# Building the one-hot matrices of the PEER gate spreading on VectorE alone, four tokens at a time

## The chip, the cores and the metric

One core of a Trainium2 chip runs the whole kernel. The metric is the device time of one launch in microseconds (us); a time is compared as the median of several runs. Engines are called as in the profile: PE is TensorE (PEld its weight loads), DVE is VectorE, ACT is ScalarE, POOL is GpSimd, SP is SyncE, which here only issues DMAs.

## What is computed

One layer of a hybrid decoder for 528 prompt and 8 sample tokens: RWKV time mixing and differential attention, a merge, and then the PEER mixer, in which the change lies. For each token and each of 8 heads PEER picks 16 experts out of 128 x 128, each named by two keys, and weights them with a gate:

```python
e1 = jnp.take_along_axis(i1, ci // PEER_TOPK, axis=-1)
e2 = jnp.take_along_axis(i2, ci % PEER_TOPK, axis=-1)
idx = e1 * N_KEYS + e2
gate = jax.nn.softmax(sc, axis=-1)
hid = jnp.einsum('td,thkd->thk', xb, u_tab[ib])
hid = jax.nn.gelu(hid, approximate=False) * gb
out = jnp.einsum('thk,thkd->td', hid, v_tab[ib])
```

For 392 of the 520 tokens the kernel runs all experts densely, and so needs for each token the 128 x 128 matrix of its gates, zero where an expert was not picked.

## The kernel before, in words

The stages run one after the other, each in a block of its own; a block ends when all its engines are through. `peer_choose` ends with the tile `eT` of 128 partitions (8 heads x 16 picks) x 3 x 392 tokens: first key, second key and gate of each pick. `peer_spread` makes the gate matrices out of it, `split_columns` splits the activations, `peer_experts` runs the experts for some 1,230 us, and `store_rows` writes the result.

`peer_spread` makes one token's matrix by one fp32 product (two PE records a token): `A` (128 picks x 128 keys) has a one where the first key of the pick is, `B` has the gate of the pick where its second key is, and `A` transposed times `B` is the matrix of gates. `c["iota"]` holds 0 to 127 in every partition, and `A` and `B` are comparisons with it. The matrices go to one of four places in PSUM (`pm`, two tokens each), from there by a copy of ACT into the tiles `M` (keys x tokens), and from there by SP's queue to DRAM, in four stores: tokens 0 to 135, 136 to 263, 264 to 359 (these into `scratch_gates`) and 360 to 391 (into `scratch_last`), which `SPREAD` lists. The third piece uses the tile of the first again, and the fourth that of the second, so ACT waits for their stores there. SP waits for all four stores at the end of its part, so the next stage begins only when the last one has landed.

The stage before the change is a loop of 49 turns of 8 tokens (`TB` 8), in four groups of two (`TS` 2), on all engines. Within a turn:

- DVE copies the turn's columns of `eT` into `et` (L2177), builds all eight `B` (L2185, each a comparison and a product with two per-partition operands) and the two `A` of group 2 (L2184, one per-partition operand).
- POOL copies the first keys into `e1` (L2160), does one tiny addition for each of its groups (L2166), and builds the four `A` of groups 1 and 3 (L2169).
- ACT builds the two `A` of group 0 of the next turn, by an absolute value and a clipped difference (L2135, L2137), and then copies the four groups out of PSUM (L2150).
- PE (L2122) waits in each group for the builders and for the place in PSUM.

All queues are in order. The semaphores `hot`, `first_hot` and `near` tell PE of the builders, `done` tells them and ACT of PE, `out` tells PE of ACT, and `ready` tells SP that a piece is complete in `M`.

Of the kernel before, what the change touches and what calls it, by code (L numbers as in the profile page):

```python
# [17 lines left out]
ALU = mybir.AluOpType  # L18
ACT = mybir.ActivationFunctionType
AX = mybir.AxisListType  # L20

P = 128
# [8 lines left out]
DT = TQ - SPARSE  # L31
# [13 lines left out]
PH, TOPK, KEYS = 8, 16, 128  # L45
# [72 lines left out]
def sc(nc):  # L118
    return nc.scalar.activation
# [1105 lines left out]
def attend_prompt(nc, ins, c, proj, v_tok, oT, past, rows_out):  # L1225
# [5 lines left out]
    with Stage(nc, "att") as s:  # L1231
        dist = s.sb("dist", [P, WM])
        S = [[s.sb(f"S{b}{e}", [P, WM]) for e in range(2)] for b in range(2)]
        A = s.sb("A", [P, WM])
        AT = s.sb("AT", [P, TT, P])
# [31 lines left out]
        def _(pe):  # L1267
# [15 lines left out]
            for n, (h, i) in enumerate(steps):  # L1283
# [3 lines left out]
                for j, w in blocks(i):  # L1287
                    last = nc.tensor.transpose(pT[0:w, j, :], A[:, j * P:j * P + w], c["ident"][:, :])
                last.then_inc(turned, 1)
# [33 lines left out]
        def _(dve):  # L1323
# [16 lines left out]
            for n, (h, i) in enumerate(steps):  # L1340
# [4 lines left out]
                if n:  # L1345
                    dve.wait_ge(turned, n)
                chain(nc.vector.tensor_scalar(A[:, 0:w], x[1][:, 0:w], q[:, 1, 3:4], None, ALU.mult))
                nc.vector.scalar_tensor_tensor(out=A[:, 0:w], in0=x[0][:, 0:w], scalar=q[:, 0, 2:3], in1=A[:, 0:w],
                                               op0=ALU.mult, op1=ALU.add).then_inc(mixed, 1)
# [251 lines left out]
def merge_branches(nc, ins, c, mix, gates, gscr, xT, mixed):  # L1601
# [6 lines left out]
    NT = 2 * KD  # L1608
    A = [m if m < 2 else 2 * m for m in range(KD)]
    B = [m + 2 if m < 2 else 2 * m + 1 for m in range(KD)]  # L1610
    O = [NT + j for j in range(KD)]
    with Stage(nc, "close") as s:
# [40 lines left out]
        def _(pe):  # L1653
# [11 lines left out]
            def recurrent(m):  # L1665
                pe.wait_ge(lows, m + 1)
                if m == 0:
                    pe.wait_ge(ylow, RB)
                tile(A[m], m, (yh, yl), 0, RB)

            def attended(m):
                if m == 0:
                    pe.wait_ge(ylow, KD)
                tile(B[m], m, (yh, yl), RB, KD)

# [40 lines left out]
        def _(act):  # L1716
            def split(n):
                b = n % 2
                act.wait_ge(loaded[b], 32 * (n // 2 + 1))
                if n >= 2:  # L1720
                    act.wait_ge(done, (B[n - 2] if n - 2 < KD else O[n - 2 - KD]) + 1)
                sc(nc)(wh[b][:, :, :], wt[b][:, :, :], ACT.Copy).then_inc(highs, 1)
# [38 lines left out]
        def _(dve):  # L1761
# [16 lines left out]
            def attended(m):  # L1778
                dve.wait_ge(done, B[m] + 1)
                v.tensor_tensor(halves(t[:, :]), acc[B[m] % 3][:, :, 0:H], halves(gates[:, KD + m, :]), ALU.mult).then_inc(taken, 1)  # L1780
                dve.wait_ge(taken, B[m] + 1)
                v.tensor_tensor(mixed[:, m, :], mixed[:, m, :], t[:, :], ALU.add).then_inc(mixd, 1)
                dve.wait_ge(mixd, m + 1)
# [80 lines left out]
SPREAD = [(0, P + DEC), (P + DEC, P), (2 * P + DEC, 96), (360, 32)]  # L1864
TAIL = SPREAD[-1][1]
TS = 2
TB = 8
# [208 lines left out]
def peer_spread(nc, c, eT, mscr, mlast):  # L2076

    NG = TB // TS
    with Stage(nc, "spread") as s:
        M = [s.sb(f"M{b}", [P, KEYS, P + DEC]) for b in range(2)]
        end = M[1][:, :, :].rearrange("p e t -> p (e t)")[:, 0:KEYS * TAIL].rearrange("p (e t) -> p e t", t=TAIL)
        place = [M[0], M[1], M[0], end]
        et = s.sb("et", [P, 3, TB])
        e1 = s.sb("e1", [P, 1, TB])
        e1used = s.sb("e1used", [P, NG])
        A = [s.sb(f"A{g}", [P, TS, KEYS]) for g in range(NG)]  # L2090
        B = [s.sb(f"B{g}", [P, TS, KEYS]) for g in range(NG)]
        pm = [s.ps(f"pm{g}", [P, 4, KEYS])[:, 0:TS, :] for g in range(NG)]
        far = s.sb("far", [P, TS, KEYS])
        estep, e1step, hot, first_hot, ready, farstep, near = (
            s.sem(n) for n in ("estep", "e1step", "hot", "first_hot", "ready", "farstep", "near"))
        done, out = ([s.sem(f"{n}{g}") for g in range(NG)] for n in ("done", "out"))
        stored = [s.sem(f"stored{b}") for b in range(2)]
        blk = s.block()

        @blk.sync  # L2100
        def _(sp):
            for n, (t0, w) in enumerate(SPREAD):
                sp.wait_ge(ready, n + 1)
                where = mscr[:, :, t0:t0 + w] if n + 1 < len(SPREAD) else mlast
                sp.dma_start(where, place[n][:, :, 0:w]).then_inc(stored[n % 2], 16)
            for b in range(2):
                sp.wait_ge(stored[b], 16 * len(SPREAD[b::2]))

        @blk.tensor
        def _(pe):  # L2110
            for g in range(NG):
                pe.sem_inc(done[g], 1)
            with pe.Fori(0, DT // TB) as i:
                for g in range(NG):
                    pe.wait_ge(hot, i * NG + (g + 2))
                    if g == 0:
                        pe.wait_ge(near, i + 1)
                    if g % 2:
                        pe.wait_ge(first_hot, i * (NG // 2) + (g // 2 + 2))
                    pe.wait_ge(out[g], i + 1)  # L2120
                    for t in range(TS):
                        last = nc.tensor.matmul(pm[g][:, t, :], A[g][:, t, :], B[g][:, t, :], start=True, stop=True)  # L2122
                    last.then_inc(done[g], 1)

        @blk.scalar
        def _(act):
            for g in range(NG):
                act.sem_inc(out[g], 1)

            keys1 = eT[:, :, :].rearrange("p q t -> p (q t)")  # L2130

            def first_matrices(i):

                for t in range(TS):
                    sc(nc)(far[:, t, :], c["iota"][:, :], ACT.Abs, bias=keys1[:, bass.ds(i * TB + t, 1)], scale=-1.0).then_inc(farstep, 1)  # L2135
                act.wait_ge(farstep, i * TS + TS)
                sc(nc)(A[0][:, :, :], far[:, :, :], ACT.Relu, bias=c["ones"][:, 0:1], scale=-1.0).then_inc(near, 1)  # L2137

            first_matrices(0)
            for n, (t0, w) in enumerate(SPREAD):  # L2140
                if n >= 2:
                    act.wait_ge(stored[n % 2], 16 * (n // 2))
                with act.Fori(t0 // TB, (t0 + w) // TB) as i:
                    act.wait_ge(near, i + 1)
                    act.wait_ge(done[0], i + 2)
                    first_matrices(i + 1)
                    for g in range(NG):
                        act.wait_ge(done[g], i + 2)
                        at = bass.ds(i * TB + (g * TS - t0), TS)
                        sc(nc)(place[n][:, :, at].rearrange("p e t -> p t e"), pm[g][:, :, :], ACT.Copy).then_inc(out[g], 1)  # L2150
                for g in range(NG):
                    act.wait_ge(out[g], (t0 + w) // TB + 1)
                act.sem_inc(ready, 1)

        @blk.gpsimd
        def _(pool):
            pool.sem_inc(first_hot, 1)
            with pool.Fori(0, DT // TB) as i:
                pool.wait_ge(first_hot, i * (NG // 2) + 1)
                nc.gpsimd.tensor_copy(e1[:, :, :], eT[:, 0:1, bass.ds(i * TB, TB)]).then_inc(e1step, 1)  # L2160
                for g in range(1, NG, 2):
                    if g == 1:
                        pool.wait_ge(e1step, i + 1)

                    pool.wait_ge(done[g], i + 1)
                    nc.gpsimd.tensor_tensor(e1used[:, g:g + 1], c["iota"][:, 0:1], c["iota"][:, 0:1], ALU.add)  # L2166
                    for t in range(TS):
                        q = g * TS + t
                        last = nc.gpsimd.tensor_scalar(A[g][:, t, :], c["iota"][:, :], e1[:, 0, q:q + 1], None, ALU.is_equal)  # L2169
                    last.then_inc(first_hot, 1)  # L2170

        @blk.vector
        def _(dve):
            dve.sem_inc(hot, 1)
            with dve.Fori(0, DT // TB) as i:
                dve.wait_ge(hot, i * NG + 1)
                nc.vector.tensor_copy(et[:, :, :], eT[:, :, bass.ds(i * TB, TB)]).then_inc(estep, 1)  # L2177
                dve.wait_ge(estep, i + 1)
                for g in range(NG):
                    dve.wait_ge(done[g], i + 1)  # L2180
                    for t in range(TS):
                        q = g * TS + t
                        if g % 2 == 0 and g > 0:
                            nc.vector.tensor_scalar(A[g][:, t, :], c["iota"][:, :], et[:, 0, q:q + 1], None, ALU.is_equal)  # L2184
                        last = nc.vector.tensor_scalar(B[g][:, t, :], c["iota"][:, :], et[:, 1, q:q + 1], et[:, 2, q:q + 1],  # L2185
                                                       ALU.is_equal, ALU.mult)
                    last.then_inc(hot, 1)


def peer_experts(nc, ins, c, xh, xl, mscr, mlast, acc, xs, ys, rows_of, gate_of, spare):  # L2190
# [444 lines left out]
```

## Time and profile before

| | |
|---|---|
| median of 3 runs | 2730.26 us (2728.03 to 2732.02) |
| the profiled execution | 2726.09 us, of which the span from the first to the last instruction is 2724.7 us |
| busy share of the span | PE 85%, PEld 78%, DVE 67%, POOL 35%, ACT 29% |
| spreading, first to last instruction of its builders and copies | 1305.3 to 1460.4 us |
| its last store landed | 1480.7 us |
| experts and the stages behind it | 1481.5 us to the end |

A line "idle before" in a view gives the time in which the engine stood before the instructions of this group, and who released it. Durations of instructions of one engine overlap by a little, since the next one starts before the last one is written; so the time that a row of them takes is read from starts, not from the sum of durations. In a view in order of time, neighbours of one kind are merged into one line, whose second column is the time from the start of the first to the end of the last.

### The profile page before, as it was taken

What the parts mean: (1) busy time and instruction counts of PE and PEld (TensorE: products, weight loads), DVE (VectorE), ACT (ScalarE), POOL (GpSimd) and SP (SyncE); (2) the same over time, 40 slices, a digit from 0 to 9 for tenths busy, and PEclk for the clock granted to TensorE, in tenths of its full rate; (3) what the DMA queues carried; (4) which work ended last, traced back from release to release, by engine and by line L of the source; (5) the groups of instructions that cost most, each with busy time, mean ns of one, the idle gap of its engine ahead of it and who ended that gap; (6) DMA issues with size and microseconds to landing.
All of it is one profiled execution on the core that took longest, in us unless ns stands there. A gap on an engine that the chain in (4) does not pass through costs nothing. (4 is left out here: it accounts for less than half of the span.)

```text
span 2724.7 us, 48183 instructions
## 1 busy us (share of the span) xinstructions
PE 2319.4 (85%) x17291; PEld 2119.5 (78%) x17291; DVE 1818.2 (67%) x3727; ACT 794.6 (29%) x1413; POOL 959.9 (35%) x962
## 2 busy tenths in 40 slices
PE   2999888698879889900784999999999999999998
PEld 2999777575624778800563999999999999999998
DVE  3561555544483635999894678777786777777776
ACT  2322111122321311100895332333323333233331
POOL 2000000000022000323895555656555555565652
PEclk8999888896578999955897999999999999999999
DMA  2233000223084412100089776676776767767661
GB/s 67 70 97 104 6 3 3 63 69 95 22 260 151 148 39 72 54 0 0 0 207 235 290 261 245 244 267 238 261 250 211 259 230 257 243 243 258 237 241 53
DMA packets 239323, 412.40 MB, mean 151 GB/s; under 512 B 46981, under 2 KB 172352, under 8 KB 221921
## 3 DMA queue, kind: packets, MB, share of 16 engines
q1 hardware_dynamic: 196961, 259.74, 29.8%
q0 software_dynamic: 42240, 151.03, 15.7%
q8 instruction: 77, 1.26, 0.2%
q14 instruction: 45, 0.37, 0.0%
HBM read 375.07 MB, written 35.65 MB: 151 GB/s over the span
## 5 line engine op out<-in xcount | busy, mean ns | idle before, releaser
L2437 DVE TENSOR_TENSOR experts_G<-experts_G,experts_M 128x392 f32<-128x392 f32 x128 | 197.3, 1541 | 295.8 <-ACT experts_G L2354 295.8
L2309 PE MATMUL experts_pV<-experts_GH,experts_VH 128*128 128x392 f32 x1024 | 369.4, 361 | 0.0
L2298 PE MATMUL experts_pH<-keep_xh,experts_UH 128*128 128x392 f32 x1024 | 351.0, 343 | 0.0
L2298 PE MATMUL experts_pH<-keep_xl,experts_UH 128*128 128x392 f32 x1024 | 349.0, 341 | 0.0
L2298 PE MATMUL experts_pH<-keep_xh,experts_UL 128*128 128x392 f32 x1024 | 348.2, 340 | 0.0
L2309 PE MATMUL experts_pV<-experts_GH,experts_VL 128*128 128x392 f32 x1024 | 348.1, 340 | 0.0
L2309 PE MATMUL experts_pV<-experts_GL,experts_VH 128*128 128x392 f32 x1024 | 348.0, 340 | 0.0
L2402 POOL TENSOR_TENSOR experts_VL<-experts_V,experts_VH 128x2048 fp32r<-128x2048 f32 x64 | 294.4, 4600 | 127.0 <-ACT experts_VH L2348 126.8
L2441 DVE TENSOR_TENSOR keep_xT<-experts_pV,keep_xT 128x392 f32<-128x392 f32 x512 | 264.1, 549 | 6.2 <-PE experts_pV L2309 6.2
L1260 POOL IOTA att_dist<- 128x528 f32 x1 | 0.6, 571 | 627.7 <-POOLq L73 627.7
L2342 ACT ACTIVATE experts_UH<-experts_pU 128x512 fp32r<-128x512 f32 x256 | 151.9, 594 | 217.7 <-PE experts_pU L2288 217.7
L2354 ACT ACTIVATE experts_G<-experts_pH 128x392 f32<-128x392 f32 x128 | 63.7, 498 | 464.8 <-PE experts_pH L2298 464.8
L2309 PEld LDWEIGHTS experts_pV<-experts_GL,experts_VH 128*128 128x128 f32 x1024 | 193.3, 189 | 0.0
L2309 PEld LDWEIGHTS experts_pV<-experts_GH,experts_VH 128*128 128x128 f32 x1024 | 192.8, 188 | 0.0
L2298 PEld LDWEIGHTS experts_pH<-keep_xh,experts_UL 128*128 128x128 f32 x1024 | 192.8, 188 | 0.0
L2298 PEld LDWEIGHTS experts_pH<-keep_xh,experts_UH 128*128 128x128 f32 x1024 | 192.6, 188 | 0.0
L2298 PEld LDWEIGHTS experts_pH<-keep_xl,experts_UH 128*128 128x128 f32 x1024 | 192.5, 188 | 0.0
L2309 PEld LDWEIGHTS experts_pV<-experts_GH,experts_VL 128*128 128x128 f32 x1024 | 192.2, 188 | 0.0
L2431 DVE TENSOR_TENSOR experts_UL<-experts_pU,experts_UH 128x512 fp32r<-128x512 f32 x256 | 173.4, 678 | 9.4 <-ACT experts_UH L2342 9.2
L2288 PE MATMUL experts_pU<-keep_ident,experts_U 128*128 128x128 f32 x1024 | 155.4, 276 | 12.5 <-DMA experts_U<-in_peer_u 7.8
L2398 POOL TENSOR_TENSOR experts_GL<-experts_G,experts_GH 128x392 fp32r<-128x392 f32 x128 | 152.0, 1208 | 0.0
L2122 PE MATMUL spread_pm<-spread_B,spread_A 128*128 128x128 f32 x784 | 124.2, 296 | 32.1 <-POOL spread_A L2169 24.6
(423 smaller groups left out, 4915.8 us busy)
## 6 DMA issues: line engine op xcount, KB each, us to landing
experts_U<-in_peer_u SPq DMA_DIRECT2D x64, 1024.0 KB, 7.5
experts_V<-in_peer_v SPq DMA_DIRECT2D x64, 1024.0 KB, 6.9
experts_M<-scratch_gates SPq DMA_DIRECT2D x64, 360.0 KB
keep_K<-in_cache_k SPq DMA_DIRECT2D x64, 256.0 KB, 3.5
keep_V<-in_cache_v POOLq DMA_DIRECT2D x64, 256.0 KB, 3.9
front_w<-in_w_in SPq DMA_DIRECT2D x30, 512.0 KB, 3.9
scratch_gates<-spread_M SPq DMA_DIRECT2D x1, 8704.0 KB, 35.6
pick_w<-in_peer_wq SPq DMA_DIRECT2D x16, 512.0 KB, 4.1
```

Source lines behind the costliest of these rows:

```text
L1260: nc.gpsimd.iota(dist[:, :], pattern=[[-1, WM]], base=META + 3 * P, channel_multiplier=1, allow_small_or_imprecise_dtypes=True).then_inc(b ...
L2122: last = nc.tensor.matmul(pm[g][:, t, :], A[g][:, t, :], B[g][:, t, :], start=True, stop=True)
L2288: last = nc.tensor.transpose(pU[a][:, k, :], U[q.b][:, e, (4 * a + k) * P:(4 * a + k + 1) * P], c["ident"][:, :])
L2298: last = nc.tensor.matmul(pH[e][:, 0:DT], u[e][:, k, :], x[:, k, :], start=(k == 0 and n == 0), stop=(k == KD - 1 and n == 2))
L2309: last = nc.tensor.matmul(pV[n % 4][:, 0:DT], l, r, start=(t == 0), stop=(t == 5))
L2342: sc(nc)(UH[e][:, 4 * a:4 * a + 4, :], pU[a][:, :, :], ACT.Copy).then_inc(u_hi, 1)
L2354: sc(nc)(G[e][:, :], pH[e][:, 0:DT], ACT.Gelu).then_inc(gelued, 1)
L2398: nc.gpsimd.tensor_tensor(GL[q.b][:, e, :], G[e][:, :], GH[q.b][:, e, :].bitcast(F32), ALU.subtract).then_inc(g_lo, 1)
L2402: nc.gpsimd.tensor_tensor(VL[q.b][:, :, :], V[q.b][:, :, :], VH[q.b][:, :, :].bitcast(F32), ALU.subtract).then_inc(v_lo, 1)
L2431: nc.vector.tensor_tensor(UL[e][:, 4 * a:4 * a + 4, :], pU[a][:, :, :], UH[e][:, 4 * a:4 * a + 4, :].bitcast(F32), ALU.subtract).then_inc( ...
L2437: nc.vector.tensor_tensor(G[e][:, :], G[e][:, :], M[q.b][:, e, :], ALU.mult).then_inc(gated, 1)
L2441: nc.vector.tensor_tensor(acc[:, n, 0:DT], pV[n % 4][:, 0:DT], acc[:, n, 0:DT], ALU.add).then_inc(added, 1)
```

## The change

POOL and ACT build nothing any more. DVE builds the `A` of four tokens by one instruction, a `tensor_tensor` comparison of the first keys (each repeated along 128 columns) with `iota` (repeated for the four tokens), 128 x 512 in all, and then four `B`, as before but straight from `eT`. `A` and `B` are rings of three such units. The loops are written out: 98 units of four tokens. PE waits once a unit for `second`, and per group of two tokens for `out`; ACT waits per group for `done` and copies. SP waits for `out` itself. The tokens, the products, the four stores and the four places in PSUM are the same.

```diff
-    NG = TB // TS
+    NG = 4
+    TB = 4
+    NU = DT // TB
+    RING = 3
...
-                sp.wait_ge(ready, n + 1)
+                sp.wait_ge(out, 2 * ((t0 + w) // TB))
...
+            for u in range(NU):
+                pe.wait_ge(second, u + 1)
+                for g in range(2):
+                    v = 2 * u + g
+                    if v >= NG:
+                        pe.wait_ge(out, v - NG + 1)
+                    for t in range(2):
+                        last = nc.tensor.matmul(pm[v % NG][:, t, :], A[u % RING][:, 2 * g + t, :], B[u % RING][:, 2 * g + t, :],
+                                                start=True, stop=True)
+                    last.then_inc(done, 1)
...
-            def first_matrices(i):
-
-                for t in range(TS):
-                    sc(nc)(far[:, t, :], c["iota"][:, :], ACT.Abs, bias=keys1[:, bass.ds(i * TB + t, 1)], scale=-1.0).then_inc(farstep, 1)
-                act.wait_ge(farstep, i * TS + TS)
-                sc(nc)(A[0][:, :, :], far[:, :, :], ACT.Relu, bias=c["ones"][:, 0:1], scale=-1.0).then_inc(near, 1)
...
+                if n >= 2 and u * TB == t0:
                     act.wait_ge(stored[n % 2], 16 * (n // 2))
...
+                for g in range(2):
+                    v = 2 * u + g
+                    act.wait_ge(done, v + 1)
+                    at = u * TB + 2 * g - t0
+                    sc(nc)(place[n][:, :, at:at + 2].rearrange("p e t -> p t e"), pm[v % NG][:, :, :], ACT.Copy).then_inc(out, 1)
...
-        @blk.gpsimd
-        def _(pool):
-            pool.sem_inc(first_hot, 1)
-            with pool.Fori(0, DT // TB) as i:
...
-                    for t in range(TS):
-                        q = g * TS + t
-                        last = nc.gpsimd.tensor_scalar(A[g][:, t, :], c["iota"][:, :], e1[:, 0, q:q + 1], None, ALU.is_equal)
-                    last.then_inc(first_hot, 1)
...
+            iota = c["iota"][:, :].unsqueeze(1).to_broadcast([P, TB, KEYS])
+            for u in range(NU):
+                if u >= RING:
+                    dve.wait_ge(done, 2 * (u - RING) + 2)
+                e1 = eT[:, 0, u * TB:(u + 1) * TB].unsqueeze(2).to_broadcast([P, TB, KEYS])
+                nc.vector.tensor_tensor(A[u % RING][:, :, :], e1, iota, ALU.is_equal).then_inc(first, 1)
+                for t in range(TB):
+                    q = u * TB + t
+                    last = nc.vector.tensor_scalar(B[u % RING][:, t, :], c["iota"][:, :], eT[:, 1, q:q + 1], eT[:, 2, q:q + 1],
+                                                   ALU.is_equal, ALU.mult)
+                last.then_inc(second, 1)
```

## Rows read from the trace of the kernel before

**Rows 1.** The page: span, busy time, clock in 40 slices.
```profile
span 2724.7 us, 48183 instructions
PE 2319.4 (85%) x17291; PEld 2119.5 (78%) x17291; DVE 1818.2 (67%) x3727; ACT 794.6 (29%) x1413; POOL 959.9 (35%) x962
PEclk8999888896578999955897999999999999999999
```

**Rows 2.** Busy time in stretches: to third store, to fourth, to stage's end, the rest.
```profile
core 0: us, PE busy (x) PEld busy (x) DVE busy (x) ACT busy (x) POOL busy (x), PEclk, DMA share, GB/s
1305.30:1448.20 142.90, 114.72 (x724) 92.88 (x724) 134.64 (x506) 138.51 (x318) 131.47 (x319) 0.98 0.52 121
1448.20:1460.60 12.40, 9.44 (x60) 7.52 (x60) 8.82 (x33) 11.70 (x28) 9.95 (x25) 1.00 1.10 230
1460.60:1481.50 20.90, 0.00 (x0) 0.00 (x0) 0.00 (x0) 0.00 (x0) 0.00 (x0) 0.52 1.09 265
1481.50:2724.70 1243.20, 1219.98 (x7216) 1208.07 (x7216) 921.69 (x1300) 386.56 (x588) 687.01 (x448) 0.99 0.67 239
```

**Rows 3.** DMA issues of the stage: KB each, us to landing.
```profile
scratch_gates<-spread_M SPq DMA_DIRECT2D x1, 6144.0 KB, 27.7
scratch_last<-spread_M SPq DMA_DIRECT2D x1, 2048.0 KB, 20.1
scratch_gates<-spread_M SPq DMA_DIRECT2D x1, 8192.0 KB, 34.2
```

**Rows 4.** In order of time: third and fourth store, next stage's first copy.
```profile
1448.18 0.53 SPq L2105 DMA_DIRECT2D scratch_gates<-spread_M  x1
1460.57 11.69 SPq L2105 DMA_DIRECT2D scratch_last<-spread_M  x1
1481.54 1.79 ACT L1851 ACTIVATE keep_xh<-keep_xn 128x392 fp32r<-128x392 f32 x4 [21.14 <-PEq L73]
```

**Rows 5.** Instructions on `spread_et`: ns min/median/max, first and last start.
```profile
L2185 DVE TENSOR_SCALAR spread_B<-keep_iota,spread_et x392: 331/340/459, 1305.6 to 1457.0; 128x128 f32<-128x128 f32 x196
L2184 DVE TENSOR_SCALAR spread_A<-keep_iota,spread_et x98: 270/274/328, 1306.8 to 1456.3; 128x128 f32<-128x128 f32 x98
L2177 DVE COPY spread_et<-keep_eT x49: 177/177/180, 1305.4 to 1454.5; 128x24 f32 x49
```

**Rows 6.** DVE in order of time, one turn of 8 tokens.
```profile
1358.06 1.21 DVE L2185 TENSOR_SCALAR spread_B<-keep_iota,spread_et 128x128 f32<-128x128 f32 x4
1359.19 0.27 DVE L2184 TENSOR_SCALAR spread_A<-keep_iota,spread_et 128x128 f32<-128x128 f32 x1
1359.38 0.33 DVE L2185 TENSOR_SCALAR spread_B<-keep_iota,spread_et 128x128 f32<-128x128 f32 x1
1359.64 0.27 DVE L2184 TENSOR_SCALAR spread_A<-keep_iota,spread_et 128x128 f32<-128x128 f32 x1
```

**Rows 7.** DVE in order of time, the broadcast comparison of `peer_choose`.
```profile
1087.82 2.89 DVE L2057 TENSOR_TENSOR pick_one<-pick_rf,keep_iota 128x1280 f32<-128x1280 f32 x2
```

**Rows 8.** Groups of DVE by shape: busy us, mean ns, idle before.
```profile
L2057 DVE TENSOR_TENSOR pick_one<-pick_rf,keep_iota 128x1280 f32<-128x1280 f32 x16 | 23.1, 1488 | 0.3
L1787 DVE TENSOR_TENSOR close_ml<-keep_xn,close_mh 128x520 fp32r<-128x520 f32 x8 | 5.6, 699 | 0.2
L1347 DVE TENSOR_SCALAR att_A<-att_S,att_st 128x528 f32<-128x528 f32 x4 | 2.0, 495 | 1.1 <-PE att_pT L1288 1.0
L1347 DVE TENSOR_SCALAR att_A<-att_S,att_st 128x144 f32<-128x144 f32 x4 | 1.2, 294 | 0.4 <-DVE att_st L1344 0.3
```

**Rows 9.** Busy time while L1347 runs (columns as in rows 2).
```profile
660.00:740.00 80.00, 67.37 (x235) 43.19 (x232) 44.07 (x115) 28.62 (x97) 0.69 (x4) 0.50 0.13 40
```

**Rows 10.** PE in order of time: four tokens at full clock, then at half.
```profile
1407.78 1.16 PE L2122 MATMUL spread_pm<-spread_B,spread_A 128*128 128x128 f32 x8 [0.46 <-POOL spread_A L2169]
1307.99 1.70 PE L2122 MATMUL spread_pm<-spread_B,spread_A 128*128 128x128 f32 x7
```

**Rows 11.** PE's busy time and granted clock in two stretches.
```profile
1305.00:1311.00 6.00, 4.45 (x21) 0.50 0.00 0
1311.00:1461.00 150.00, 119.72 (x765) 1.00 0.59 135
```

**Rows 12.** ACT in order of time: one turn's four copies out of PSUM.
```profile
1358.74 2.02 ACT L2150 ACTIVATE spread_M<-spread_pm 128x256 f32 x4
```

**Rows 13.** Who waited for whom in the stage.
```profile
PEld spread_pm L2122 <- POOL spread_A L2169: 45.5, 93, 0.8
```

More of the change, by code:

```diff
@@ L2086, in peer_spread @@
         place = [M[0], M[1], M[0], end]
[L2087 to L2096, printed above, removed]
+        A = [s.sb(f"A{g}", [P, TB, KEYS]) for g in range(RING)]
+        B = [s.sb(f"B{g}", [P, TB, KEYS]) for g in range(RING)]
+        pm = [s.ps(f"pm{g}", [P, 4, KEYS])[:, 0:2, :] for g in range(NG)]
+        first, second, done, out = (s.sem(n) for n in ("first", "second", "done", "out"))
         stored = [s.sem(f"stored{b}") for b in range(2)]
@@ L2110, in _ @@
         def _(pe):
[L2111 to L2120, printed above, removed]
-                    for t in range(TS):
-                        last = nc.tensor.matmul(pm[g][:, t, :], A[g][:, t, :], B[g][:, t, :], start=True, stop=True)
-                    last.then_inc(done[g], 1)
+            for u in range(NU):
[8 more added lines that the diff above has]
+                    last.then_inc(done, 1)
@@ L2125, in _ @@
         @blk.scalar
         def _(act):
-            for g in range(NG):
-                act.sem_inc(out[g], 1)
-            keys1 = eT[:, :, :].rearrange("p q t -> p (q t)")
-            def first_matrices(i):
-                for t in range(TS):
-                    sc(nc)(far[:, t, :], c["iota"][:, :], ACT.Abs, bias=keys1[:, bass.ds(i * TB + t, 1)], scale=-1.0).then_inc(farstep, 1)
-                act.wait_ge(farstep, i * TS + TS)
-                sc(nc)(A[0][:, :, :], far[:, :, :], ACT.Relu, bias=c["ones"][:, 0:1], scale=-1.0).then_inc(near, 1)
@@ L2139, in _ @@
-            first_matrices(0)
-            for n, (t0, w) in enumerate(SPREAD):
-                if n >= 2:
-                    act.wait_ge(stored[n % 2], 16 * (n // 2))
[L2143 to L2153, printed above, removed]
@@ L2155, in _ @@
-        @blk.gpsimd
-        def _(pool):
-            pool.sem_inc(first_hot, 1)
-            with pool.Fori(0, DT // TB) as i:
[L2159 to L2167, printed above, removed]
-                        q = g * TS + t
-                        last = nc.gpsimd.tensor_scalar(A[g][:, t, :], c["iota"][:, :], e1[:, 0, q:q + 1], None, ALU.is_equal)
-                    last.then_inc(first_hot, 1)
+            for u in range(NU):
+                n = next(i for i, (t0, w) in enumerate(SPREAD) if u * TB < t0 + w)
+                t0 = SPREAD[n][0]
+                if n >= 2 and u * TB == t0:
+                    act.wait_ge(stored[n % 2], 16 * (n // 2))
+                for g in range(2):
[3 more added lines that the diff above has]
+                    sc(nc)(place[n][:, :, at:at + 2].rearrange("p e t -> p t e"), pm[v % NG][:, :, :], ACT.Copy).then_inc(out, 1)
@@ L2172, in _ @@
         @blk.vector
         def _(dve):
[L2174 to L2187, printed above, removed]
+            iota = c["iota"][:, :].unsqueeze(1).to_broadcast([P, TB, KEYS])
@@ new lines, in _ @@
+            for u in range(NU):
+                if u >= RING:
[7 more added lines that the diff above has]
+                last.then_inc(second, 1)
```

## Prediction

> **What bounds the kernel now.** I began with the page, to see how much of the kernel the change can touch: PE is at 85% of a span of 2724.7 us [rows 1], but the change lies in one stage, and what stands behind it does not overlap it. The busy time in stretches shows the frame: the builders work from 1305.3 to 1460.6, then all engines stand still until 1481.5, and only then do the 1243 us of the rest begin, in which PE is busy 98% of the time [rows 2]. So whatever moves the end of this stage moves the end of the kernel by as much.
>
> Two limits lie in the stage one behind the other. The end is set by SP's queue: the third store (6144 KB) goes out at 1448.18 and lands 27.7 us later, at 1475.9; the fourth goes out at 1460.57 and lands 20.1 us later, at 1480.7, and the next stage's first copy follows at 1481.54 [rows 3, 4]. The fourth is a third of the bytes and was issued 15 us before the third landed, yet it lands only 4.8 us after it: it queues. So the end is the issue of the third store plus 32.5 us, and the fourth may be issued up to some 10 us later before it counts. What counts is therefore when token 360 is complete in `M`, not when the last one is.
>
> That time is set by the pace of the loop: the copies that open DVE's turns start at 1305.4 first and 1454.5 last, 49 of them, so a turn of 8 tokens takes 149.1 / 48 = 3.11 us [rows 5]. Up to the third store ACT is busy 138.5 of 142.9 us, DVE 134.6 and POOL 131.5 [rows 2]: a balance of three engines with ACT ahead, and PE waits for POOL's matrices 93 times [rows 13]. Per four tokens the bar to beat is 1.55 us.
>
> **The change, part by part.** What comes off costs nothing any more: POOL's and ACT's builders, the loop's registers and branches, and the copy into `et`. ACT keeps the copies: four take 2.02 us with their overlap [rows 12], so two take about 1.0 us. PE keeps its two records a token: at full clock four tokens take 1.16 us from the first start to the last end [rows 10]. Both are under the bar. The one engine left with builders is DVE, and its unit of four tokens is one comparison of 512 columns and four `B`.
>
> A `B` first. Its shortest duration is 331 ns [rows 5], but starts are what counts: a `B` at 1359.38 is followed by the next instruction at 1359.64, 0.26 us later, and an `A` (274 ns) by the next after 0.19 [rows 6]. So an instruction starts some 0.077 us before the last one is finished, and a `B` takes 331 - 77 = 254, seen as 0.26; I take 0.257 us. The four in a row of the same turn take longer: (1.21 - 0.33) / 3 = 0.293 us [rows 6]. There DVE waits for its copy and shares the moment with POOL, which works in 92% of the stage [rows 2]. Neither is left after the change, so I take the low value and keep 0.293 for the range.
>
> Then the comparison. The same operation, both inputs repeated and one of them `iota`, stands in the trace with 1280 columns: 1488 ns alone, and two in 2.89 us, so 1.40 us from start to start [rows 7, 8]. Another two-input instruction of 520 columns takes 699 ns [rows 8]; the slope between them is 789 ns for 760 columns, 1.04 ns a column. For 512 columns that is 699 - 8 = 691 ns and 0.61 us from start to start. Built singly, the four `A` would be 4 x 0.19 = 0.78 us, so the batching itself saves 0.17 us of DVE a unit; the trouble is that six of eight `A` come to DVE from engines that ran beside it.
>
> The unit is 0.606 + 4 x 0.257 = 1.634 us (0.606 is 1.40 less 768 columns at 1.04, with 0.61 from the 520 columns beside it), against 1.55 now. DVE is then the bound alone: PE (1.16) and ACT (1.0) fit under it, a ring of three units lets DVE run ahead, and a place in PSUM comes free two units later.
>
> Now the sum to the third store. DVE's first instruction can start a little earlier, for the copy at 1305.40 [rows 5] and the loop's set-up go; I say 1305.1. Tokens 0 to 359 are 90 units: 90 x 1.634 = 147.1, to 1452.2. Behind that lie the end of the last `B` (0.08), PE's four tokens (1.16), ACT's last copy (0.65) and some 0.2 us for three semaphores: 2.1 us, so the third store goes out at 1454.3. Before it was 1448.18 [rows 4]. The difference is +6.1 us. The last 8 units take 13.1 us where the old loop took 12.4, so the fourth store still queues behind the third, and the stage ends 6.1 us later.
>
> The earlier stores hide. The second goes out after 66 units, at 1305.1 + 107.8 + 2.1 = 1415.0, and lands 34.2 us later [rows 3], at 1449.2; ACT needs its tile at about 1453.6. That cover is 4 us thin; without it ACT would hold back PE through the four places of `pm`, but the third store would be out by then. The copies' waits on `done` are in the order in which PE works, and SP has only the four stores queued. The idle GpSimd gains nothing later, since its next work waits for the block's end.
>
> Against the profiled execution (2726.09 us) the sum is 2732.2. The median of the runs is 4.2 us higher, so I forecast 2730.26 + 6.1 = 2736.4 us.
>
> A rule of the Trainium skill speaks for much more. "VectorE: DVE Perf Modes", in the section on the TRN2 errata, prices an SBUF instruction at 58 cycles plus columns over mode. By it a `B` in the two-element mode would be 127 ns and the comparison 594 ns, and the unit 1.10 us; the trace does not agree, for a `B` takes 0.257 us from start to start.
>
> **The rivals.**
>
> *The pace of `B` stays at 0.293.* If the slow four in a row [rows 6] come from something other than POOL and the copy, the unit is 0.606 + 1.172 = 1.778, and 90 of them 160.0 us: 12.9 us more than above, 2749 us. Against it: the 0.26 stands in the same turn beside a working POOL. 8 in 100.
>
> *PE's clock falls.* The granted clock is 1.00 through 150 us, with pauses of PE of 0.46 us and less [rows 10, 11]. Afterwards PE works in one burst a unit and pauses 1.634 - 1.16, about 0.5 us, with four tokens per 1.634 us instead of 1.55. That is near, but lower in work. At half the clock a record takes (1.70 - 0.42) / 6 = 0.213 us [rows 10], four tokens 1.71, a little more than DVE's 1.634: PE would be the bound for as long as it lasts, at most 90 x 0.075 = 6.7 us more, 2743 us. In the first microseconds at half clock [rows 11] the ring takes it up. 8 in 100.
>
> *Instructions come late.* The loops are written out, so all engines fetch new code while stores run. No wait in these rows shows a price; from nothing to 3 us, and 4 in 100 that it is the cause of a time beyond my own range.
>
> *Faster: a `B` is really shorter.* If its 0.257 holds a share of POOL's presence in every single case, an idle POOL makes it shorter. The kernel turns faster once the unit is below (147.1 - 6.1) / 90 = 1.567 us, a `B` at 0.240. At an `A`'s 0.19 the unit is 1.37, 90 of them 123.3, and the time 2730.3 + 6.1 - 23.8 = 2713. The Trainium skill ("SBUF — State Buffer", section "SBUF: two separate sides") says that VectorE's two-port instructions and GpSimd exclude each other on a shared port pair for whole instructions, which leans this way. Against it: while POOL is idle (0.69 of 80 us) a one-operand instruction of 144 columns takes 294 ns, and the slope to 528 columns is 0.52 ns a column [rows 8, 9]; at 128 columns that is 286 ns, and the `A` beside a working POOL takes 274. Nothing is left to win. 7 in 100.
>
> *Much faster: the page's cost of 58 cycles.* If the distance between starts in the old loop were made by its waits alone, the unit would be near 1.1 us, PE's burst of 1.16 next in line; with 1.16 the third store goes out at 1305.1 + 104.4 + 2.1 = 1411.6, unless it queues behind the second (out at 1383.8, landing at 1418), and the gain is some 30 to 36 us: about 2697 us. The rows with 0.26 and no wait between two instructions speak against it. 2 in 100.
>
> **How the numbers follow.** The forecast case has 71 in 100, with its own range from 2733 to 2741 (the comparison at 0.60 or 0.62 is 1 us either way, a `B` at 0.250 or 0.265 is 2.5 us, and the medians themselves differ by 1 to 2 us). The range of 2732.5 to 2745 takes in the clock and late instructions; beyond it lie the slow `B` (8) and the two faster cases (9). About 0.2%, 5.5 us, is what a measurement of this kernel can tell from no change, and my 6.1 is just above it: of the 71 I give 43 to slower and 28 to the same. With the rivals that makes 0.63 slower (43 + 8 + 8 + 4), 0.28 the same, 0.09 faster.
>
> **What would show it.** In the new profile: DVE without idle time in the stage, 392 `B` at 331 to 335 ns and 98 comparisons at about 691; the last unit 160 us after the first; the third store near 1454.3 and the fourth near 1467.5; the next stage at 1487.6; PE waiting for DVE about 98 times, for half a microsecond; ACT idle a third of the time; the clock at 1.00. Wrong would be: waits of DVE on PE, a clock of 0.5 inside the stage, starts of `B` not 0.257 apart, or a fourth store that lands later than 4.8 us after the third.

## The result and the profile after

The changed kernel takes 2735.36 us (median of 20 runs, 2729.02 to 2742.64), the kernel before beside it 2728.10 us (20 runs, 2722.38 to 2738.59). The ratio is 1.0027, with a 95% interval from 1.0018 to 1.0036: slower by 7.3 us, between 4.9 and 9.8. The profiled execution took 2733.18 us with a span of 2731.7.

The page first. DVE's busy time grew by 17 us and POOL's fell by 141, which would look like a bargain if the stage were not bound by DVE:

```profile
span 2731.7 us, 45939 instructions
PE 2312.0 (85%) x17291; PEld 2115.7 (77%) x17291; DVE 1835.0 (67%) x3678; ACT 752.6 (28%) x1263; POOL 818.4 (30%) x619
```

Then the busy time in stretches, cut as in [rows 2]. In the stage DVE is busy 147.3 of 147.7 us, ACT two thirds and POOL not at all; the granted clock is 0.50 to 1312 and 1.00 from there on.

```profile
core 0: us, PE busy (x) PEld busy (x) DVE busy (x) ACT busy (x) POOL busy (x), PEclk, DMA share, GB/s
1305.30:1453.00 147.70, 105.36 (x719) 88.97 (x720) 147.34 (x453) 98.16 (x180) 0.00 (x0) 0.98 0.50 118
1487.13:2731.70 1244.57, 1220.77 (x7216) 1208.65 (x7216) 922.08 (x1300) 386.87 (x588) 686.95 (x448) 0.99 0.67 238
```

The builders and the stores (ns min/median/max, first and last start), and then the stores' landings (us after the issue), to be set beside [rows 3 to 5]:

```profile
L2136 DVE TENSOR_TENSOR spread_A<-keep_eT,keep_iota x98: 685/701/721, 1305.7 to 1463.4; 128x512 f32<-128x512 f32 x98
L2139 DVE TENSOR_SCALAR spread_B<-keep_iota,keep_eT x392: 339/356/378, 1306.3 to 1464.8; 128x128 f32<-128x128 f32 x196
L2099 SPq DMA_DIRECT2D scratch_gates<-spread_M x3: 533/544/657, 1363.0 to 1454.1; - x3
L2099 SPq DMA_DIRECT2D scratch_last<-spread_M x1: 10789/10789/10789, 1467.1 to 1467.1; - x1
scratch_gates<-spread_M SPq DMA_DIRECT2D x1, 6144.0 KB, 27.3
scratch_last<-spread_M SPq DMA_DIRECT2D x1, 2048.0 KB, 19.2
```

98 comparisons start within 157.7 us, so a unit takes 157.7 / 97 = 1.626 us. The third store goes out at 1454.1 and lands at 1481.4, the fourth lands at 1486.3, 4.9 us later, as before. One unit in order of time shows who waits: DVE's rows have no idle time, PE stands 0.47 us a unit and ACT 0.53.

```profile
1359.34 0.69 DVE L2136 TENSOR_TENSOR spread_A<-keep_eT,keep_iota 128x512 f32<-128x512 f32 x1
1359.48 1.16 PE L2112 MATMUL spread_pm<-spread_B,spread_A 128*128 128x128 f32 x8 [0.47 <-DVE spread_B L2139]
1359.94 1.12 DVE L2139 TENSOR_SCALAR spread_B<-keep_iota,keep_eT 128x128 f32<-128x128 f32 x4
1360.23 1.10 ACT L2127 ACTIVATE spread_M<-spread_pm 128x256 f32<-128x256 f32 x2 [0.53 <-PE spread_pm L2112]
1360.97 0.69 DVE L2136 TENSOR_TENSOR spread_A<-keep_eT,keep_iota 128x512 f32<-128x512 f32 x1
```

A profile's span mixes the change with scatter: the last tile of the stage ahead is begun at 1303.4 us in the profile of before, at 1304.1 in that of after, and between 1301.4 and 1308.6 in the eleven profiles below, though nothing ahead was changed. So the traces are compared from that tile on:

| us | before | after | |
|---|---|---|---|
| last tile of the stage ahead (`eT`) to DVE's first instruction in the stage (before: the copy into `et`) | 2.0 | 1.6 | -0.4 |
| from there to the third store | 142.8 | 148.4 | +5.6 |
| third store to the next stage's first copy | 33.35 | 33.0 | -0.3 |
| the stage, together | 178.1 | 183.0 | +4.9 |
| next stage's first copy to the last instruction | 1243.2 | 1244.6 | +1.4 |

That is 6.4 us, within the interval of the medians. The stage gives 4.9 of it; the last line was not in the forecast, and the last group of experiments is about it.

### The profile page after: what moved, and what is told of

Its sections match the earlier page's. It is cut to its first block and busy times, and to the rows that moved or that the text cites. A ratio compares the mean times of both kernels' runs of the same rounds, so it can differ in the third digit from the quotient of the medians.

```text
span 2731.7 us, 45939 instructions
## 1 busy us (share of the span) xinstructions
PE 2312.0 (85%) x17291; PEld 2115.7 (77%) x17291; DVE 1835.0 (67%) x3678; ACT 752.6 (28%) x1263; POOL 818.4 (30%) x619
## 5 line engine op out<-in xcount | busy, mean ns | idle before, releaser
L2112 PE MATMUL spread_pm<-spread_B,spread_A 128*128 128x128 f32 x784 | 115.0, 291 | 47.4 <-DVE spread_B L2139 47.4
```

The costliest lines, as they stand in the source:

```text
L2112: last = nc.tensor.matmul(pm[v % NG][:, t, :], A[u % RING][:, 2 * g + t, :], B[u % RING][:, 2 * g + t, :], start=True, stop=True)
```

## The experiments

All are edits of the changed kernel unless they say otherwise; ratios are to the kernel before, with 95% intervals.

### Four single comparisons in place of one

```diff
-                nc.vector.tensor_tensor(A[u % RING][:, :, :], e1, iota, ALU.is_equal).then_inc(first, 1)
+                for t in range(TB):
+                    q = u * TB + t
+                    nc.vector.tensor_scalar(A[u % RING][:, t, :], c["iota"][:, :], eT[:, 0, q:q + 1], None, ALU.is_equal)
```

> The changed kernel, but DVE builds the four A of a unit by four single comparisons instead of one of 512 columns. Theory (DVE alone sets the pace, unit = sum of distances between starts): the unit goes from 1.626 us to 4 x 0.196 + 4 x 0.257 = 1.81 us, the third store goes out 90 x 0.186 = 16.7 us later than in the changed kernel, so some 24 us (0.88%) over the kernel before. Rival (DVE has slack, or the fixed price is hidden between instructions of one kind): the unit stays at 1.63, time as the changed kernel, 0.27% over before.

Measured: 1.0083 (1.0059 to 1.0106), 2752.6 us.

```profile
L2137 DVE TENSOR_SCALAR spread_A<-keep_iota,keep_eT x392: 274/335/425, 1307.7 to 1483.6; 128x128 f32<-128x128 f32 x196
L2140 DVE TENSOR_SCALAR spread_B<-keep_iota,keep_eT x392: 334/398/488, 1308.5 to 1484.6; 128x128 f32<-128x128 f32 x196
```

The stage takes 199.5 us, 16.5 more than after the change; the theory said 16.7. The instruction behind an `A` starts 0.196 us after it and the one behind a `B` 0.256, all of them within 9 ns. DVE alone sets the pace, and the batching by itself is a gain, of 0.18 us a unit.

### More work late, and the same work early

```diff
+                if u >= 90:            # in the second kernel: 40 <= u < 48
+                    for k in range(2):
...
+                        nc.vector.tensor_tensor(spare[k][:, :, :], e1, iota, ALU.is_equal).then_inc(first, 1)
```

> The changed kernel with two more comparisons of 512 columns into a spare tile in each of the last 8 units (tokens 360 to 391), 16 x 0.606 = 9.7 us of DVE. Theory (the stage ends by the third store's issue plus 32 us, the fourth only queues behind it): the fourth store goes out at about 1476.8 instead of 1467.1, lands still about 5 us after the third, and the time is that of the changed kernel, 0.27% over before. Rival (the stage ends by the last builder): 9.7 us more, 0.62% over before.

> The same 16 extra comparisons, but in units 40 to 47. Both theories: third and fourth store go out 9.7 us later, time 17 us (0.62%) over before. If DVE had slack in the middle of the stage, less than that.

Measured: late 1.0016 (1.0004 to 1.0029), 2734.7 us; early 1.0055 (1.0040 to 1.0070), 2744.3 us. The stage takes 183.4 us with the late work and 192.7 with the early, 0.3 and 9.7 us more than without. The stores of the late version, and below them their landings:

```profile
L2100 SPq DMA_DIRECT2D scratch_gates<-spread_M x3: 534/544/661, 1365.8 to 1457.0; - x3
L2100 SPq DMA_DIRECT2D scratch_last<-spread_M x1: 635/635/635, 1480.5 to 1480.5; - x1
scratch_gates<-spread_M SPq DMA_DIRECT2D x1, 6144.0 KB, 27.6
scratch_last<-spread_M SPq DMA_DIRECT2D x1, 2048.0 KB, 8.9
```

The fourth store went out 10.5 us later after the third than in the changed kernel (23.5 instead of 13.0), and its landing took 8.9 us instead of 19.2: at 1489.4 it is in DRAM 4.8 us behind the third, as always. Ten microseconds of the last builders are free, and the same ten before token 360 are paid in full. That the third store sets the end is shown.

### GpSimd busy beside DVE

```diff
+        @blk.gpsimd
+        def _(pool):
+            for n in range(240):
+                if n >= 2:
+                    pool.wait_ge(theirs, n - 1)
+                nc.gpsimd.tensor_scalar(idle[n % 2][:, :], c["iota"][:, :], eT[:, 0, n:n + 1], None, ALU.is_equal).then_inc(theirs, 1)
```

> The changed kernel, with GpSimd making 240 comparisons of 128 columns into tiles of its own, which nobody reads, all through the stage. Theory (the B at 0.293 us in the loop before were slowed by GpSimd, which its mean of 357 ns against 331 at least shows): B's mean goes back to about 357 ns, the unit from 1.63 to about 1.73 or more, the third store 10 to 15 us later, some 0.6 to 0.8% over before. Rival (the slow starts came from DVE's own copy and waits): the unit stays at 1.63, 0.27% over before. Third possibility (GpSimd's instructions and the 512-column comparison exclude each other for their whole length): unit over 2 us, more than 30 us.

Measured: 1.0065 (1.0039 to 1.0090), 2747.6 us. The stage is 9.2 us longer than in the changed kernel, but 4.2 of these stand behind the third store and are my own making: the 240 instructions took longer than planned, the last began 36 us after the third store, and the block waited for it. What answers the question is the pace up to that store. The stage's instructions (busy us, mean ns):

```profile
L2135 POOL TENSOR_SCALAR spread_idle<-keep_iota,keep_eT 128x128 f32<-128x128 f32 x209 | 172.3, 843 | 7.7 <-POOLq L73 7.7
L2147 DVE TENSOR_SCALAR spread_B<-keep_iota,keep_eT 128x128 f32<-128x128 f32 x392 | 113.6, 349 | 0.0
L2144 DVE TENSOR_TENSOR spread_A<-keep_eT,keep_iota 128x512 f32<-128x512 f32 x98 | 66.5, 679 | 3.3 <-PEq L73 3.3
```

From the first builder to the third store it takes 153.4 us instead of 148.4, 0.055 us more a unit. Four `B` in a row now take 1.16 us, so (1.16 - 0.335) / 3 = 0.275 from start to start, against 0.256; the comparison's 0.602 did not change at all. GpSimd pays: 843 ns a piece on average where it took 608 in the kernel before. Neither theory was right in size: GpSimd costs DVE something, but half of what I had said at the least.

The single starts in the trace show where it goes. All 98 `B` that began up to 0.06 us behind the start of a GpSimd comparison were followed by the next instruction after 0.307 to 0.352 us; of the other 293, all but one were followed after 0.255 to 0.259. GpSimd's other comparisons began just ahead of DVE's long one, took about 1.12 us themselves and cost DVE nothing.

In the old loop's row of four `B` the distances are 0.298, 0.307, 0.270 and 0.257 us (medians of 48 turns). The first and the third stand behind a `B` that began 0.06 to 0.09 us after a GpSimd comparison and is itself longer (376 and 348 ns). They make about half of what the row's 0.293 has above 0.256. The other half is the second distance, between the first group of two tokens and the next, behind a `B` of the usual 333 ns. It cannot be the wait on the loop's own copy, which lies ahead of the row; what holds DVE there is not shown.

### One operand less for a `B`

```diff
-                    last = nc.vector.tensor_scalar(B[u % RING][:, t, :], c["iota"][:, :], eT[:, 1, q:q + 1], eT[:, 2, q:q + 1],
+                    last = nc.vector.tensor_scalar(B[u % RING][:, t, :], c["iota"][:, :], eT[:, 1, q:q + 1], 0.0625,
                                                   ALU.is_equal, ALU.mult)
```

> The changed kernel with the constant 0.0625 in place of the gate in B, so B has one per-partition operand instead of two (the gates are left out). Theory (what is paid is a fixed price per operand and instruction, 0.257 - 0.196 = 0.061 us for the second one): the unit goes from 1.626 to 1.626 - 4 x 0.061 = 1.38 us, the third store out 22 us earlier than in the changed kernel, 0.5% faster than before. Rival (a B costs what its columns cost, operands are free): the unit stays at 1.63.

Measured: 0.9945 (0.9930 to 0.9961), 2714.8 us, for a kernel that leaves out the gates and so computes something else; it serves to time DVE alone.

```profile
L2139 DVE TENSOR_SCALAR spread_B<-keep_iota,keep_eT x392: 280/309/350, 1309.4 to 1444.4; 128x128 f32<-128x128 f32 x196
L2099 SPq DMA_DIRECT2D scratch_gates<-spread_M x3: 534/544/660, 1357.9 to 1435.5; - x3
```

The instruction behind a `B` now starts 0.196 us after it, and the third store goes out 126.8 us after the first builder, 21.7 less than in the changed kernel (22 expected). The second per-partition operand costs 0.060 us in an instruction of 128 columns: 0.24 us a unit, more than the batching saves.

### Builders shared again: with GpSimd, and with GpSimd and ACT

```diff
+    MINE = [u for u in range(NU) if u % 5 in (1, 3)]
+    ACTS = [u for u in range(NU) if u % 5 == 4]        # in the second kernel only
...
+            for u in MINE:
+                if u >= RING:
+                    pool.wait_ge(done, 2 * (u - RING) + 2)
+                for t in range(TB):
+                    q = u * TB + t
+                    last = nc.gpsimd.tensor_scalar(A[u % RING][:, t, :], c["iota"][:, :], eT[:, 0, q:q + 1], None, ALU.is_equal)
+                last.then_inc(theirs, 1)
```

In these units DVE leaves out its comparison and builds only the four `B`, and `A` is a ring of six. ACT's share is the old pair of an absolute value and a clipped difference, one piece between two copies.

> The changed kernel, but GpSimd builds the A of two of every five units, by single comparisons, in a ring of six for A (B stays in a ring of three). Theory (DVE's starts set the pace, GpSimd adds only 0.055 us a unit to DVE, as the run with a busy GpSimd showed): per five units DVE needs 3 x 0.602 + 20 x 0.256 + 0.15 = 7.1 us and GpSimd 8 x 0.79 = 6.3, so 1.42 us a unit instead of 1.626, the third store 19 us earlier than in the changed kernel, 0.5% faster than before (2715). Rival (the two engines shut each other out once GpSimd's work is waited for): above 1.5 us a unit, and PE waits for GpSimd as in the kernel before.

> As the last, and ACT builds the A of one more of every five units, a piece between two copies. Theory: DVE 2 x 0.602 + 20 x 0.256 + 0.15 = 6.5 us per five units, 1.30 a unit, ACT 5 x 1.04 + 1.9 = 7.1 us of its own, which by its copies' distances may be nearer to 6.5: between 1.30 and 1.42 a unit, so 0.5 to 0.9% faster than before. Rival (ACT's builders hold up the copies and PE runs out of places in PSUM): slower than the version with GpSimd alone.

Measured: with GpSimd 0.9977 (0.9966 to 0.9989), 2721.8 us; with ACT too 0.9939 (0.9926 to 0.9953), 2712.8 us, which only its sister further down beats. The first missed its number:

```profile
L2150 DVE TENSOR_TENSOR spread_A<-keep_eT,keep_iota x59: 676/679/693, 1303.0 to 1445.6; 128x512 f32<-128x512 f32 x59
L2100 SPq DMA_DIRECT2D scratch_gates<-spread_M x3: 533/544/661, 1355.0 to 1437.7; - x3
```

It takes 134.7 us from the first builder to the third store, 13.8 less than after the change and not 19. DVE explains it. Its `B` start 0.277 us apart on average instead of 0.256, and (3 x 0.602 + 20 x 0.277) / 5 = 1.469 us a unit is what the trace has: (134.7 - 2.1) / 90 = 1.473. I had carried over 0.055 us a unit from the run with the idle work, where half of GpSimd's comparisons fell to the long comparison and cost DVE nothing; with fewer of those on DVE more of GpSimd's work meets a `B` (134 of 391 distances are over 0.275 us, against 99). The second came out at 125.7 us, 1.37 a unit, where (2 x 0.602 + 20 x 0.282) / 5 gives 1.369. Its waits, who for whom (us, times, longest):

```profile
PEld spread_pm L2120 <- DVE spread_B L2167: 38.8, 74, 3.8
POOL spread_A L2153 <- PE spread_pm L2120: 27.5, 33, 1.4
ACT spread_M L2144 <- PE spread_pm L2120: 10.7, 17, 2.8
```

PE waits for DVE's `B`, and never for GpSimd, which itself stands 27 us waiting for PE. The rival, that the two engines shut each other out and a unit takes over 1.5 us, falls.

### The kernel before once more, and PE's code moved

> The kernel before once more, for a second profile of it. The changed kernel and four relatives of it took 1244.5 to 1245.9 us from the first copy behind the stage to the last instruction, the one profile of before 1243.2. If that 1.4 us belongs to the change, this profile shows about 1243.2 again; if it is scatter between executions, it may show anything from 1243 to 1246. The stage itself should take 178.1 us again, from the last tile of the stage ahead to the first copy behind it.

Measured: the stage 178.1 us again, and the rest 1243.1:

```profile
1484.50:2727.60 1243.10, 1219.91 (x7216) 0.99 0.67 239
```

So the rest is the same within 0.1 us in both profiles of before, and 1244.3 to 1245.9 in the eight of kernels with written-out loops and no instructions added to PE's queue. Scatter between executions would not part them so. ACT's first work on a `V` of the experts shows where it lies, in this second profile of before and then in the changed kernel:

```profile
1503.43 1.91 ACT L2348 ACTIVATE experts_VH<-experts_V 128x2048 fp32r<-128x2048 f32 x1
1507.42 1.91 ACT L2302 ACTIVATE experts_VH<-experts_V 128x2048 fp32r<-128x2048 f32 x1
```

That is 18.9 and 20.3 us behind the stage, and from there to the last instruction it takes 1224.2 and 1224.3 us. So nearly all of the 1.4 us stands ahead of the first `V`. The traces part at the experts' first loads. SP's queue in order of time, the same two profiles:

```profile
1489.77 0.43 SPq L2270 DMA_DIRECT2D experts_M<-scratch_gates  x1
1490.25 0.46 SPq L2271 DMA_DIRECT2D experts_M<-scratch_last  x1
1490.76 0.67 SPq L2274 DMA_DIRECT2D experts_V<-in_peer_v  x1
```

```profile
1492.38 0.43 SPq L2224 DMA_DIRECT2D experts_M<-scratch_gates  x1
1492.86 1.49 SPq L2225 DMA_DIRECT2D experts_M<-scratch_last  x1
1494.39 0.50 SPq L2228 DMA_DIRECT2D experts_V<-in_peer_v  x1
```

The same issue takes 1.49 us instead of 0.46. The DMA queues of the changed kernel between 1491 and 1495 (packets, MB, share of 16 engines) show that a piece of code of 16 KB is loaded meanwhile:

```profile
q8 instruction: 1, 0.02, 1.4%
```

It starts at 1493.0 in the packets, 5.9 us behind the stage; in the kernel before such a piece comes at 16.9.

```diff
+            for _ in range(100):          # 30 in the second kernel
+                pe.sem_inc(first, 1)
```

> The changed kernel with 100 instructions more in PE's queue behind the last product of the stage (increments of a semaphore that nobody waits for, some 0.05 us each, while PE stands idle for 20 us). Theory: in all kernels with the loops written out, PE's queue loads a 16 KB piece of its code 5.9 us behind the stage, just when SP issues the load of the last gates for the experts, and that issue takes 1.49 us instead of 0.46; this delays the experts' start by 1.3 us and is the 1.4 us by which the rest of the kernel is longer (1244.6 against 1243.1). Moved by 100 instructions the piece comes at another time, the issue takes 0.46 again and the rest 1243.1 +- 0.3. Rival (the slow issue belongs to something else in the changed stage, such as SP's own code): it stays at 1.49 and 1244.6.

> The same with 30 instructions instead of 100. If the place of the piece matters to the instruction, 30 may move it out of the way too; if it is fetched when PE comes to a stand at the experts' first wait, 30 may leave it where it is, at 5.9 us, and the issue at 1.49. A control: the added instructions themselves should cost nothing.

Measured, one execution each (2737.9 and 2735.8 us, too few to rank): the piece of code is loaded 16.4 and 16.2 us ahead of the next stage instead of 5.9 behind, none comes near the issue, and the issue takes 0.46 in both. With 30:

```profile
1494.63 0.43 SPq L2226 DMA_DIRECT2D experts_M<-scratch_gates  x1
1495.11 0.46 SPq L2227 DMA_DIRECT2D experts_M<-scratch_last  x1
1495.61 0.59 SPq L2230 DMA_DIRECT2D experts_V<-in_peer_v  x1
```

The first work on a `V` comes 19.5 and 19.2 us behind the stage instead of 20.3 (18.9 and 19.0 in the two profiles of before). The rest takes 1243.8 us with 100 instructions, where the theory had 1243.1 and 0.3 either way; with 30 it takes 1245.0, since the last stage, the stores of the outputs, was 1.5 us longer there. And the gain is given back ahead: from the third store to the next stage it takes 33.9 us in both, 0.9 more than in the changed kernel, as the third store itself lands 28.3 us after its issue and not 27.3. The piece of code is now loaded while that store runs; that it slows the store is a guess, not shown. The place of the code explains the slow issue; that it explains all of the 1.4 us is not shown.

> The version with builders on DVE, GpSimd and ACT, with the 100 instructions as well. Theory: the stage as there, 160.3 us, and the rest 1.3 us shorter, 1243.1: 0.61 to 0.66% faster than before. Rival: as the version without them, 1244.3 for the rest.

Measured: 0.9941 (0.9928 to 0.9954), 2711.2 us, which is not to be told from the version without the instructions. Its rest takes 1243.3 us, 1.0 less than without them and near the theory's 1243.1, but its stage 161.1 instead of 160.3. As a remedy the shift is worth nothing.

## Why the prediction came out as it did

The forecast was +6.1 us and 2736.4; the medians say +7.3 (4.9 to 9.8) and 2735.4. The main mechanism held, one term was missing, and two of its reasons did not hold. The nearness of the 2736.4 is partly luck: it stood on a median of 2730.26 us from 3 runs, and from the 2728.10 of the 20 runs the same sum gives 2734.2.

- **Where the end comes from.** The third store plus some 32 us, with the fourth queued behind it, held in both traces, and the pair of late and early work shows it: 0.3 against 9.7 us.
- **The unit.** 1.634 us predicted, 1.626 measured: 0.602 for the comparison (0.606) and 0.256 for a `B` (0.257). Reading it from starts and not from durations was what mattered. In the changed kernel `B` takes 356 ns and the comparison 701, not the 331 to 335 and 691 that I announced, and the starts did not move for it (255 to 259 ns and 601 to 608). What the batching saves was put at 0.17 us from 4 x 0.19 = 0.78, which is 0.76; the starts say 4 x 0.196 - 0.602 = 0.18. The forecast did not use it.
- **The start and the tail of the pipeline.** Predicted: 0.3 us gained at the start, 2.1 us behind the last `B`. Measured: 0.4 gained, and 148.4 - 90 x 1.626 = 2.1. The third store was to go out 6.1 us later and did so by 5.3, measured from the last tile of the stage ahead; 90 times the 0.008 us of the unit are most of the difference. The thin cover of the second store held too: no wait of ACT for a store stands in the trace.
- **The rest of the kernel, at nothing.** This step failed. It costs 1.4 us in the profiles, which begin with an issue of SP's that takes 1.49 us while a piece of code is loaded. I had priced late code only inside the stage ("from nothing to 3 us"), not what a shifted position does behind it. That the sum came near all the same is luck in part: the stage came out 1.2 us better than forecast, by 0.8 up to the third store and 0.3 behind it.
- **Why the old loop's `B` was slow.** I put it down to GpSimd and the copy together and took neither share. GpSimd's is about half; the other half stands between two groups of the row, where no copy is waited for. The term of the sum was right all the same, as neither slowed a `B` in the changed kernel.
- **The clock.** 1.00 through the stage, with pauses of 0.47 us in each unit, and half clock only to 1312, in PE's first 4.6 us of work there, where it cost nothing: DVE's starts kept their distances. PE's pauses did not bring the rival about.
- **The port.** The Trainium skill ("SBUF — State Buffer", section "SBUF: two separate sides") has the loser of the shared port blocked for a whole instruction. The traces agree for GpSimd, whose comparisons took up to 1147 ns instead of 592. They do not for DVE, whose comparison of two tensors stayed at 0.602 from start to start though a GpSimd comparison had begun 0.04 us ahead of it, and whose `B` grew by 0.02 on average. The idle GpSimd gave DVE nothing that the sum had not counted, so the faster rival fell.
- **The cost formula.** The Trainium skill ("VectorE: DVE Perf Modes", section on the TRN2 errata) has 58 cycles plus columns over mode, by which a `B` is an estimated 127 ns. The starts say 256, and 196 with one operand less: the second per-partition operand has a price of its own, 0.06 us.

## What to carry to other kernels

When work is gathered on one engine, add up the distances between starts of what it will have, and hold the sum against the pace that several engines reach together: fewer and larger instructions saved 0.18 us a unit here, and giving up two helpers cost more (1.626 us a unit against 1.55). Then ask which of the stage's transfers ends last and which instruction's time it inherits; ten microseconds behind that point were free, and before it none. The idle engines were worth having back: with three of five units' `A` built elsewhere the same unrolled loop is 0.6% faster than the kernel before.

## What the runs showed of the hardware

- DVE's recorded durations drift while its pace stands still. With GpSimd idle the `B`, whose shortest is 329 to 340 ns, had medians of 342, 356, 396 and 434 ns in different kernels, and the comparison 686, 701, 740 and 778, yet their starts were 256 and 602 ns apart in all of them. Within a stage the durations grow from the first units to the last. What makes them is not shown. With GpSimd at work beside it the medians were 335 and 679. From the slowest of these one reads:

```profile
L2137 DVE TENSOR_TENSOR spread_A<-keep_eT,keep_iota x98: 684/778/842, 1303.3 to 1470.7; 128x512 f32<-128x512 f32 x98
L2147 DVE TENSOR_SCALAR spread_B<-keep_iota,keep_eT x392: 340/434/498, 1303.9 to 1472.0; 128x128 f32<-128x128 f32 x196
```

- A DMA issue of SP's took 1.48 to 1.68 us instead of 0.46 in seven kernels in which 16 KB of code were loaded at that moment; in an eighth (the early extra work) the code came 0.1 us later, 6.0 us behind the stage, and it was the next issue that took 1.32 us instead of 0.67. Where no code was loaded there, in both profiles of before and the three with PE's code moved, it took 0.46.
- A comparison on GpSimd costs DVE 0.05 to 0.1 us when a `B` begins up to 0.06 us behind it, and nothing when DVE's comparison of 512 columns does; beside that one it takes itself up to 0.55 us longer. On average over GpSimd's instructions that is 0.03 us in the run with idle work and 0.05 and 0.065 in the two that share the builders (the `B`'s extra time, shared out: 391 x 0.014 / 209, 391 x 0.021 / 156 and 391 x 0.026 / 156).
